# A transformer layer with routed experts: the staging copy of the gate weights goes from GpSimd to ScalarE

### Which function is being tuned?

```python
def hier_moe(h, w_rg, w_re, w_gate, w_up, w_down):
    ...                                   # router: comb[n, e], two experts of a group for each token
    act = jax.nn.silu(jnp.einsum('nd,edf->nef', xf, w_gate)) * jnp.einsum('nd,edf->nef', xf, w_up)
    act = act * comb.astype(act.dtype)[..., None]
    return jnp.einsum('nef,efd->nd', act, w_down).reshape(b, t, dm)
```

### What does the change do?

GpSimd no longer copies the gate weights; it only gathers rows, one turn ahead. ScalarE does the copies, in its program order: quarter 0 of the next turn after Silu, quarters 1 and 2 after the copy of actT, quarter 3 after the copy of y. The first turn's four quarters stand ahead of the loop and the last turn behind it. The copies no longer wait for each quarter of TensorE's use: they stand behind the Silu, which waits for the last quarter. In the waits on loads nothing changes.

```diff
-        turn_count = sb(top, "turn_count", [1, 3], I32)
+        turn_count = sb(top, "turn_count", [1, 2], I32)
...
-                    dve.tensor_scalar(turn_count[:, 1:2], total[:, 0:1], -1.0, None, ALU.add)
-                    L(dve.tensor_scalar(turn_count[:, 2:3], total[:, 0:1], -2.0, None, ALU.add))
+                    L(dve.tensor_scalar(turn_count[:, 1:2], total[:, 0:1], -1.0, None, ALU.add))
...
-                    def copy_gate(turn, quarters, e, later=True):
-                        held = ring[:, bass.ds(gate_slot(e), 1), :].rearrange("p o (c n) -> p (o c) n", n=FF)
-                        for q in quarters:
-                            pool.wait_ge(g_loaded[q], turn * 16 + 16)
-                            if later:
-                                pool.wait_ge(gu_used[q], turn)
-                            pool.tensor_copy(w_g[:, quarter(q), :], held[:, quarter(q), :]).then_inc(g_copied[q], 1)
-
-                    expert_of = lambda turn: pool.value_load(experts[0:1, bass.ds(turn, 1)], min_val=0, max_val=NE - 1)
-                    before_last = count(pool, 2)
                     gather(0)
-                    copy_gate(0, range(4), expert_of(0), later=False)
-                    pool.wait_ge(h_turned, 1)
-                    gather(1)
-                    with pool.Fori(0, before_last) as turn:
-                        e = expert_of(turn + 1)
-                        copy_gate(turn + 1, (0, 1), e)
-                        pool.wait_ge(h_turned, turn + 2)
-                        gather(turn + 2)
-                        copy_gate(turn + 1, (2, 3), e)
-                    copy_gate(before_last + 1, range(4), expert_of(before_last + 1))
+                    with pool.Fori(0, count(pool, 1)) as turn:
+                        pool.wait_ge(h_turned, turn + 1)
+                        gather(turn + 1)
...
                 @block.scalar
                 def _(act):
+                    def copy_gate(turn, q):
+                        held = ring[:, bass.ds(gate_slot(expert_of(turn)), 1), :].rearrange("p o (c n) -> p (o c) n", n=FF)
+                        act.wait_ge(g_loaded[q], turn * 16 + 16)
+                        act.copy(w_g[:, quarter(q), :], held[:, quarter(q), :]).then_inc(g_copied[q], 1)
+
...
-                    with act.Fori(0, count(act, 0)) as turn:
+                    expert_of = lambda turn: act.value_load(experts[0:1, bass.ds(turn, 1)], min_val=0, max_val=NE - 1)
+                    for q in range(4):
+                        copy_gate(0, q)
+                    last = count(act, 1)
+                    with act.Fori(0, last) as turn:
                         activate(turn)
+                        copy_gate(turn + 1, 0)
                         keep_act(turn)
+                        copy_gate(turn + 1, 1)
+                        copy_gate(turn + 1, 2)
                         keep_y(turn)
+                        copy_gate(turn + 1, 3)
+                    activate(last)
+                    keep_act(last)
+                    keep_y(last)
```

### What does the profiler show before the change?

One profiled execution on the slowest core, in us unless ns is written; L12 is line 12 of the kernel. 1 busy time (PEld: TensorE's weight loads), 2 busy tenths in 40 slices (PEclk: granted clock), 3 DMA queues, 4 the chain that ended last, 5 costly groups with the idle time before them and its releaser, 6 DMA issues. The chain is left out here.

```text
span 1607.3 us, 27516 instructions
## 1 busy us (share of the span) xinstructions
PE 1386.7 (86%) x10524; PEld 857.5 (53%) x10524; DVE 682.8 (42%) x1199; ACT 330.3 (21%) x734; POOL 247.9 (15%) x176
## 2 busy tenths in 40 slices
PE   7999999998999798778999899587889878887554
PEld 4478887777888566544544664433334333333221
DVE  3154333433553455574100223525455545654225
ACT  3001001222433244474000222111011111111102
POOL 0000000003000000000000000055344534453230
PEclk9999999999998699798999999789899989998877
DMA  9244547434430477104932234788958899859995
GB/s 346 104 171 168 188 146 259 149 120 171 172 112 7 144 233 233 47 1 172 310 111 105 96 114 187 298 321 367 377 245 326 353 421 375 367 191 418 421 422 217
DMA packets 108676, 360.96 MB, mean 225 GB/s; under 512 B 16462, under 2 KB 44150, under 8 KB 80290
## 3 DMA queue, kind: packets, MB, share of 16 engines
q1 hardware_dynamic: 104866, 329.63, 53.9%
q0 software_dynamic: 3232, 22.16, 3.8%
q10 hardware_dynamic: 512, 8.26, 1.4%
HBM read 482.68 MB, written 17.05 MB: 311 GB/s over the span
## 5 line engine op out<-in xcount | busy, mean ns | idle before, releaser
L2509 PE MATMUL bank<-ring,hT_e 128*32 128x256 f32 x3328 | 220.2, 415 | 87.6 <-DMA ring<-in_w_exp_up 50.1
L2597 DVE TENSOR_TENSOR x<-x,bank 128x1024 f32<-128x1024 f32 x156 | 183.1, 1215 | 262.8 <-PE bank L2496 256.7
L2465 POOL COPY ring<-ring 128x2048 f32 x104 | 194.9, 1902 | 246.8 <-DMA ring<-in_w_exp_gate 236.8
L2509 PEld LDWEIGHTS bank<-ring,hT_e 128*32 128x32 f32 x3328 | 113.2, 117 | 217.9 <-issue 168.9
L1853 PE MATMUL bank<-W,mixT 128*128 128x512 f32 x256 | 112.7, 600 | 1.6 <-DVE mixT L2088 1.6
L2525 PE MATMUL bank<-W,const 128*32 128x512 f32 x832 | 95.8, 596 | 13.1 <-ACT const L2555 11.2
L2496 PE MATMUL bank<-const,own_rows 32*128 32x512 f32 (+1 forms) x600 | 92.2, 685 | 6.7 <-DVE x L2597 6.7
L1853 PEld LDWEIGHTS bank<-W,mixT 128*128 128x128 f32 x256 | 48.9, 193 | 63.0 <-issue 60.8
L2551 ACT ACTIVATE gate<-bank 64x256 f32<-64x256 f32 x26 | 9.8, 376 | 321.9 <-PE bank L2509 321.9
L1833 POOL MEMSET mix<- 128x1024 f32 x1 | 1.0, 952 | 453.9 <-PE bank L1845 453.9
L517 PE MATMUL bank<-raw,hT 128*128 128x256 f32 (+1 forms) x288 | 65.2, 384 | 0.0
(11 more groups left out here) (424 smaller groups left out, 2069.7 us busy)
## 6 DMA issues: line engine op xcount, KB each, us to landing
ring<-in_w_exp_gate SPq DMA_DIRECT2D x108, 1024.0 KB
ring<-in_w_exp_up SPq DMA_DIRECT2D x104, 1024.0 KB
W<-in_w_exp_down SPq DMA_DIRECT2D x104, 1024.0 KB
raw<-in_w_in SPq DMA_DIRECT2D x10, 2048.0 KB
raw<-in_w_in SPq DMA_DIRECT2D x8, 2096.0 KB
W<-in_w_out SPq DMA_DIRECT2D x3, 4096.0 KB, 13.5
k_in<-in_cache_sel_k SPq DMA_DIRECT2D x64, 128.0 KB, 2.3
v_in<-in_cache_sel_v SPq DMA_DIRECT2D x64, 128.0 KB, 3.4
```

Source lines behind the costliest of these rows:

```text
L2465: pool.tensor_copy(w_g[:, quarter(q), :], held[:, quarter(q), :]).then_inc(g_copied[q], 1)
L2509: mm = pe.matmul(GATE[lane, 0:256], hT[:, k, q, :], (w_g if n < 2 else w_u)[:, c, cols], start=(c == 0), stop=(c == KC - 1))
L2597: ins = dve.tensor_tensor(x[rows, r, cols], x[rows, r, cols], src[rows, :], ALU.add)
```

### How fast was the old version?

| | |
|---|---|
| median of 3 runs | 1614.92 us (1609.06 to 1617.88) |
| profiled execution | 1609.06 us, span 1607.3 us |
| mean granted TensorE clock | 0.931 of full |
| TensorE / VectorE / ScalarE / GpSimd busy | 1386.7 / 682.8 / 330.3 / 247.9 us |
| expert stage | about 1043 to 1600 us of the span |
| gate/up products (L2509) | 220.2 us busy, 87.6 us idle before them, 50.1 of it for up weights |
| gate copies on GpSimd (L2465) | 104, mean 1902 ns, 194.9 us busy |
| own_rows mask on VectorE (L2590) | 26, mean 1964 ns |
| ScalarE's Square pass, 128 x 2048 (L2570) | 1.91 us |
| from Silu to Silu | 15.8 us in the shortest full turns, often 18.5 or 20.1, 30.6 in the last single-turn experts |
| DMA in the last slices of the weights | 421 GB/s |

### Faster or slower?

Slower: a run takes 1.7% more time than it did.

The changed kernel took 1642.32 us (1639.21 to 1647.61) against 1615.66 us of the kernel before in the same comparison: ratio 1.0168, 95% interval 1.0144 to 1.0192. It is 27 us (1.7%) slower; the prediction was 1598 us.

What follows compares the result with a forecast made beforehand. The prediction took the expert stage to be limited by turns, TensorE alternating with transfers, with single-turn experts DMA-bound and two-turn experts almost. From 1614.9 us, -25 + 8 = -17 us gave 1598 us, range 1583 to 1616.

Steps and rivals of the forecast that it cites:

- The masks: Expert turns: GpSimd copies stretch VectorE's mask from 0.37 to 4.51 us, delaying hT; some 35 us hang on this overlap.
- The copy's price: Gate copy on ScalarE: about 1.9 us each, the first fitting between Silu and the copy of actT.
- About 25 of the 35 us are kept: Expert stage: two-turn experts fall to about 32 us, where DMA stops them, so about 25 of 35 us are gained.
- Two such turns, 8 us lost: Turns with late gate loads: actT waits, about 4.5 us lost; two such turns and small slips elsewhere, 8 us lost.
- Where up weights come last, the delay hides: Turns whose up weights load last: the delay from ScalarE's waiting copy hides behind DMA; no size given.
- The rival that the prediction priced at about 1626 us: Expert stage: DMA late everywhere, actT waits 3 to 5 us in ten turns, eating the masks' gain; slower had 0.12.

### Why was the prediction wrong?

It said 1598 us, a gain of 17; measured were 1642.3 us, 26.7 us more than the 1615.7 before.

**Main cause.** The change puts copies that wait for a DMA load ahead of two small copies that TensorE needs at once, on an engine that works in program order: gate quarter 0 ahead of actT (for the down product), quarters 0 to 2 ahead of y, the down product's result (for its move to the tokens). After 14 of the 26 Silus the next gate quarter had not landed. TensorE's waits for actT grew from 11.2 us in all to 114.1, and the down product, starting after such idle time at a lower granted clock (0.54 in the turn read, 1.00 in a short one), was busy 127.1 us instead of 95.8. Putting actT ahead of all of them and y behind quarter 0 alone, with the same gate copies on the same engine, gave 1608.6 us: 33.7 us back, more than the whole loss, and the waits for actT fell to 11.2 us. So ScalarE's added work does not by itself make the kernel slower; the place of the waits does. The length of the copies adds to it where they stand in the way: with their time cut to a quarter (196.0 to 47.8 us) and the changed order kept, the kernel took 1626.9 us, 15.4 us less than the changed one and still 12.8 us more than before. The Trainium skill says the same of the queue, "PSUM — Partial Sum Buffer", section "Engine vs sequencer instructions": the queues of ScalarE, VectorE and GpSimd are strict first in, first out; the trace agrees: in a turn whose gate quarter is late, actT is copied 8.0 us after Silu instead of 2.7, behind the copy of that quarter. ScalarE's table loads are no part of it: 26 before, 25 after, 1.28 us each.

**The masks: right in mechanism and size.** The prediction held that VectorE's mask took 4.51 us instead of 0.37 because GpSimd copies run through it, that hT stood behind it, and that some 35 us hung on it. Measured: the wait for hT fell from 24.5 to 0.9 us, and the eleven turns without a late load from 211.4 to 177.3 us, a gain of 34.1. Scaling the rows (hT) ahead of the mask with the copies left on GpSimd shortened the same turns by 31.6 us, though the mask stayed long, so the wait behind the mask is what the overlap costs. GpSimd's gather is not what holds the mask: in the kernel after it still overlaps it (1308.78 to 1309.81 us, the mask from 1309.23), and all 26 masks take 0.37 to 0.39 us. The Trainium skill, "SBUF — State Buffer", section "Who interferes with whom", states that a VectorE operation in a two-port mode contends with GpSimd for a shared port pair, and that the one that issues first has the pair for its whole instruction while the other is blocked. The traces agree as far as they show it: a mask that began 0.02 us after two GpSimd copies, 3.74 us together, took 3.90 us. Which mode the mask ran in, no run here shows.

**The copy's price: right.** 1.9 us forecast, 1897 ns measured, and in turns whose load is there the first copy does fit between Silu and actT as forecast (turns of 16.1 us).

**"About 25 of the 35 us are kept": too high.** This is the second step that failed. The limit that DMA sets for an expert with two turns was put at 32 us; with actT and y freed the six such experts took 34.4 to 39.0 us, the two longest behind an expert of one turn. SyncE issues up, down and gate loads in one order, and in a repeated turn its skipped gate loads still wait for the real one before; the next expert's up loads are issued after that, and DMA pauses about 4 us. Both kernels that keep short turns without the late actT, with copies on ScalarE (1608.6 us) and on GpSimd with hT ahead of the mask (1608.0 us), end only 0.4% below before: of the 35 us about 6 are kept. With a sixth of the expert bytes left out, two-turn experts fell to 32.1 us (one 32.4) and the kernel with actT and y freed from 1608.6 to 1544.5 us, so the loads hold these turns. How much of the 4 us is SyncE's wait was read from the trace and not tried apart.

**"Two such turns, 8 us lost": the step that turned the sign.** The prediction had seen that in a turn with a late gate load actT would come some 8 us later on ScalarE, and priced it at 4.5 us lost; then it counted two such turns and took the slips in the others to be small. (Two at 4.5 us are 9 us already, not 8.) Measured are 14 waits of over 5 us, eleven of them outside the last single-turn experts, and those eleven intervals grew by 59.0 us; the turn that the price was taken from grew by 7.0 us, the other one like it by 7.3. The late loads were in the trace of before: GpSimd's first copy waited for DMA 14 times and began 1.3 to 3.8 us after Silu in eight turns, 7.2 to 8.5 us in six. Three of the six lie outside the last turns, not two. The eight held TensorE up by 1.1 us at most, as actT did not stand behind them. What the count missed is that these short delays would grow: where the turn ahead gets shorter Silu comes earlier, while the load does not come earlier by as much. In one turn of the eight the copy began 1.8 us after Silu in the kernel before and 6.2 us after, behind a turn shortened from 20.1 to 16.1 us; in all 14 turns it began 5.8 to 10.8 us after Silu. The part of the 59.0 us that the order causes is 29.6 us (late turns 275.7 us, with the small copies freed 246.1); the other 29.4 us stay when the small copies are freed, where the loads hold the turns.

**"Where up weights come last, the delay hides": right only in part.** In the last three single-turn experts it hid (+0.6 us together, with TensorE waiting 11.6 us for up weights before the change). In three earlier turns, where that wait was 4.8 to 5.3 us, the interval still grew by 2.4 to 2.8 us each.

**The rival that the prediction priced at about 1626 us** had the right mechanism, an actT that waits 3 to 5 us in ten turns and eats the masks' gain. Measured: TensorE's wait for actT grew by 102.9 us, most of it in 14 late turns, so by about 7 us in each, and the eleven intervals grew by 5.4 us each on average. The lower clock after the wait, 2.97 us for one down product (6.61 against 3.64), was in neither estimate of the loss.

**A miss in the experiments.** Putting actT alone ahead of gate quarter 0, with y still behind quarters 0 to 2, was expected to bring 1600 to 1622 us and brought 1636.8: TensorE's wait for actT went (11.3 us), a wait for y (45.2 us) and longer ones for up weights (56.2 us) took its place. One blocked copy of two was enough.

### What carries over to other kernels?

Before moving work to another in-order engine, list what each of its instructions waits for, and put nothing that waits for a load ahead of something a faster engine needs now; count every turn in which that load is late, as if all the other waits that hide it were gone, and with the turns as short as the change makes them. A wait of TensorE costs more than its length where the clock falls during it (here 6.05 us of waiting, and 2.97 us more for the product behind it, at a granted clock of 0.54). And where several turns are held by one load sequence, a shorter turn is only worth what the loads let through: look at the stretch from the last landing to the next issue.

### What did the runs show of the hardware?

- GpSimd and ScalarE copy 128 x 2048 float32 from SBUF to SBUF in the same time (1902 and 1897 ns); the 100 copies of 128 x 256 took ScalarE about 0.4 us each (47.8 us less 7.3 for the four full ones of the first turn).
- A VectorE mask, 0.37 us by itself, that met two back-to-back GpSimd copies wasn't let in between them: in the two turns read it ended about 0.2 us behind both (3.90 and 4.51 us).
- After 6.05 us without work TensorE's mean granted clock over the down product's 6.61 us was 0.54; after 0.74 us it was 1.00, and the product took 3.64 us.
